# Streaming the high and low parts of a moving operand as one 512-column matmul in the feed-forward tiles of a two-layer transformer kernel

## The diff under test

In the seven products the high and the low part of x are one moving operand of 2 x 256 columns: one matmul of 512 columns with the high weight writes both results side by side into a pair of 256-column accumulators, and a matmul of 256 columns with the low weight adds to the first of the pair. The three matmuls of a triple are two. Each accumulator is twice as wide, so ScalarE's copies from PSUM (`gsum`, `usum`) and VectorE's gate and up rows take 1024 columns where they took 512. GpSimd, which had no work in these tiles, adds the two halves of each row (`fold`), and SiLU and the gated product wait for that. The four weight sums of VectorE become three (512, 512 and 1024 columns), and its third low part goes ahead of the gated product. `gsum` lies where the rotary tables were, so those are loaded behind the tiles of the block before.

```diff
 
-        usum = at("usum", [P, 4, HALF], F32, rb_at)
+        usum = at("usum", [P, 2, 2, HALF], F32, rb_at)
         T = [sb(f"tmp{i}", [P, S]) for i in range(4)]
+        cos_at = base[0]
         cosT = sb("cosT", [P, S])
         sinT = sb("sinT", [P, S])
+        gsum = at("gsum", [P, 2, 2, HALF], F32, cos_at)
         gains = sb("gains", [P, P])
         ident = sb("ident", [P, P])
...
         def tile_banks(j):
 
-            return acc[j], duo[j][:].rearrange("p (a s) -> p a s", s=HALF)
+            def pairs(bank):
+                return bank[:].rearrange("p (a l s) -> p a l s", l=2, s=HALF)
+
+            return pairs(acc[j])[:, 0], pairs(duo[j]), pairs(acc[2 + j])[:, 0]
...
+            def folds(st):
+
+                g0 = FAST * FFN_STAGE[st]
+
+                def fold(n, dst, sums):
+                    pool.wait_ge(rows_ready, n)
+                    g.tensor_tensor(dst[:].rearrange("p (a s) -> p a s", a=2), sums[:, :, 0], sums[:, :, 1], ALU.add
+                                    ).then_inc(folded, 1)
+
+                with pool.Fori(FS, KF) as f:
+                    n = 2 * (g0 + f - FS)
+                    fold(n + 1, T[0], gsum)
+                    fold(n + 2, T[2], usum)
+
...
@@ -798,19 +822,20 @@
 
                 def first_product(f, j):
                     act.wait_ge(prod_psum, 2 * (G0 + f - FS) + 1)
-                    s.activation(usum[:, 0], tile_banks(j)[0][:, half(0)], COPY).then_inc(copied, 1)
+                    s.activation(gsum[:, 0], tile_banks(j)[0], COPY).then_inc(copied, 1)
 
                 def outer_products(f, j):
                     act.wait_ge(unit_done, tile_unit(u, f) + 2)
-                    act.wait_ge(rows_ready, 2 * (G0 + f - FS))
-                    s.activation(usum[:, 2:4], tile_banks(j)[1][:, 2:4], COPY).then_inc(copied, 1)
+                    act.wait_ge(folded, 2 * (G0 + f - FS))
+                    s.activation(usum[:, 0], tile_banks(j)[2], COPY)
+                    s.activation(usum[:, 1], tile_banks(j)[1][:, 1], COPY).then_inc(copied, 1)
 
                 def running_sum(f, j):
                     act.wait_ge(prod_psum, 2 * (G0 + f - FS) + 2)
-                    s.activation(usum[:, 1], tile_banks(j)[0][:, half(0)], COPY).then_inc(copied, 1)
+                    s.activation(gsum[:, 1], tile_banks(j)[0], COPY).then_inc(copied, 1)
 
                 def fast_gate(f):
-                    act.wait_ge(rows_ready, 2 * (G0 + f - FS) + 1)
+                    act.wait_ge(folded, 2 * (G0 + f - FS) + 1)
                     gate(f, T[0][:])
...
@@ -1376,25 +1400,22 @@
                     dve.wait_ge(tx_hi, 4 * nth + i + 1)
                     v.tensor_tensor(tx[:, i, 1], tsum[:, i], f32(tx[:, i, 0]), ALU.subtract).then_inc(tx_lo, 1)
 
-                def outer_sums(w, g, slot, counts):
-
-                    for a in range(2):
-                        dve.wait_ge(raw_full[slot + a], counts[a])
+                def weight_sums(w, g, slot, counts):
+
+                    n, a, b = 3 * g, raw[:, slot], raw[:, slot + 1]
+                    for i in range(2):
+                        dve.wait_ge(raw_full[slot + i], counts[i])
+                    v.tensor_tensor(b[:, 0:KH], b[:, 0:KH], b[:, KH:KD], ALU.add).then_inc(ssum_ready, 1)
+                    dve.wait_ge(ssum_ready, n + 1)
                     dve.wait_ge(w_lo, w)
-                    v.tensor_tensor(ssum[:, UT:UT + KH], raw[:, slot, 0:KH], raw[:, slot + 1, 0:KH], ALU.subtract
+                    v.tensor_tensor(ssum[:, 0:KH], b[:, 0:KH], a[:, 0:KH], ALU.subtract).then_inc(ssum_ready, 1)
+                    dve.wait_ge(ssum_ready, n + 2)
+                    v.tensor_tensor(ssum[:, KH:3 * KH].rearrange("p (a k) n -> p a k n", a=2), raw[:, slot:slot + 2, KH:KD],
+                                    ssum[:, 0:KH].unsqueeze(1).broadcast_to([P, 2, KH, P]), ALU.subtract
                                     ).then_inc(ssum_ready, 1)
-                    dve.wait_ge(ssum_ready, 4 * g + 1)
-                    v.tensor_tensor(raw[:, slot + 1, 0:KH], raw[:, slot + 1, 0:KH], raw[:, slot + 1, KH:KD], ALU.add
-                                    ).then_inc(ssum_ready, 1)
-
-                def inner_sums(g, slot):
-
-                    dve.wait_ge(ssum_ready, 4 * g + 2)
-                    v.tensor_tensor(ssum[:, 0:KH], raw[:, slot + 1, 0:KH], raw[:, slot, 0:KH], ALU.subtract
-                                    ).then_inc(ssum_ready, 1)
-                    dve.wait_ge(ssum_ready, 4 * g + 3)
-                    v.tensor_tensor(ssum[:, KH:UT], raw[:, slot, KH:KD], ssum[:, 0:KH], ALU.subtract
-                                    ).then_inc(ssum_ready, 1)
+
...
                 w = tile_unit(u, FS)
-                outer_sums(w, G0, 0, counts_of(FS))
+                weight_sums(w, G0, 0, counts_of(FS))
                 plain(4)
                 tile_lo(w, 0, 0)
-                inner_sums(G0, 0)
                 tile_lo(w, 1, 0)
...
@@ -1434,31 +1451,28 @@
 
                     dve.wait_ge(unit_done, w + 3)
                     dve.wait_ge(copied, 3 * g + 3)
-                    v.tensor_tensor(T[0][:].rearrange("p (a s) -> p a s", a=2), banks[1][:, 0:4:3], usum[:, 0:2],
-                                    ALU.add).then_inc(rows_ready, 1)
+                    v.tensor_tensor(gsum[:], banks[1], gsum[:], ALU.add).then_inc(rows_ready, 1)
 
                 def up_row(f, w, g, banks):
 
                     dve.wait_ge(unit_done, w + 4)
                     dve.wait_ge(hid_ready, F0 + f)
-                    v.tensor_tensor(T[2][:].rearrange("p (a s) -> p a s", a=2),
-                                    banks[0][:, half(0)].unsqueeze(1).broadcast_to([P, 2, HALF]), usum[:, 2:4],
-                                    ALU.add).then_inc(rows_ready, 1)
+                    v.tensor_tensor(usum[:], banks[0].unsqueeze(1).broadcast_to([P, 2, 2, HALF]), usum[:], ALU.add
+                                    ).then_inc(rows_ready, 1)
 
                 def fast_gated(f, g, dst):
-                    dve.wait_ge(rows_ready, 2 * g + 2)
+                    dve.wait_ge(folded, 2 * g + 2)
                     gated(f, dst, T[2][:])
 
                 def fast(f, j, dst, counts):
                     w, g, banks, slot = tile_unit(u, f), G0 + f - FS, tile_banks(j), 2 * (1 - j)
-                    outer_sums(w + 4, g + 1, slot, counts)
-                    inner_sums(g + 1, slot)
+                    weight_sums(w + 4, g + 1, slot, counts)
                     tile_lo(w + 4, 0, slot)
                     tile_lo(w + 4, 1, slot)
                     gate_row(f, w, g, banks)
                     up_row(f, w, g, banks)
+                    tile_lo(w + 4, 2, slot)
                     fast_gated(f, g, dst)
-                    tile_lo(w + 4, 2, slot)
...
+            def paired(dst, slot, first, moving, start=True):
+
+                for k in range(KH):
+                    m = moving(k)
+                    w_h, w_l = wh[:, slot, first + k], wl[:, slot, first + k]
+                    t.matmul(dst, w_h, m, start=start and k == 0, stop=False, skip_group_check=True)
+                    ins = t.matmul(dst[:, 0], w_l, m[:, 0], start=False, stop=k == KH - 1, skip_group_check=True)
+                return ins
...
                 def quarter(i, j):
-                    return lambda k: (xg[:, 0, KH * i + k, half(j)], xg[:, 1, KH * i + k, half(j)])
+                    return lambda k: xg[:, :, KH * i + k, half(j)]
 
                 def xsum(i):
-                    return lambda k: (tx[:, i, 0, k], tx[:, i, 1, k])
+                    return lambda k: tx[:, i, :, k]
...
@@ -2041,22 +2064,22 @@
                     pe.wait_ge(hid_ready, KF * nth + f - 1)
                     pe.wait_ge(w_lo, w + 1)
                     x_wait(xb_lo, 1)
-                    tiles(running, 0, 0, KH, quarter(0, 0)).then_inc(prod_psum, 1)
+                    paired(running, 0, 0, quarter(0, 0)).then_inc(prod_psum, 1)
                     x_wait(xb_lo, 3)
-                    tiles(apart[:, 0], 0, KH, KH, quarter(1, 0)).then_inc(unit_done, 1)
+                    paired(apart[:, 0], 0, KH, quarter(1, 0)).then_inc(unit_done, 1)
                     pe.wait_ge(w_lo, w + 2)
                     x_wait(tx_lo, 2)
-                    tiles(apart[:, 2], 1, KH, KH, xsum(1))
-                    tiles(apart[:, 3], 1, 0, KH, xsum(0)).then_inc(unit_done, 1)
+                    paired(fourth, 1, KH, xsum(1))
+                    paired(apart[:, 1], 1, 0, xsum(0)).then_inc(unit_done, 1)
                     pe.wait_ge(w_lo, w + 4)
                     x_wait(tx_lo, 4)
                     pe.wait_ge(copied, 3 * g + 1)
-                    tiles(running, 2, 0, KH, xsum(2), start=False, onto=True).then_inc(prod_psum, 1)
+                    paired(running, 2, 0, xsum(2), False).then_inc(prod_psum, 1)
                     x_wait(xb_lo, 4)
                     pe.wait_ge(copied, 3 * g + 2)
```

(73 more changed lines are left out.)

## The computation

```python
D_MODEL = 1024
SEQ = 512
D_FF = ((8 * D_MODEL // 3 + 255) // 256) * 256   # 2816
...
def swiglu(h, w1, w3, w2):
    return (jax.nn.silu(h @ w1) * (h @ w3)) @ w2
...
    for l in range(DEPTH):
        x = x + 0.5 * rms_norm(swiglu(rms_norm(x, g[0]), ffn_w1[l, 0], ffn_w3[l, 0], ffn_w2[l, 0]), g[1])
        ...
        x = x + 0.5 * rms_norm(swiglu(rms_norm(x, g[4]), ffn_w1[l, 1], ffn_w3[l, 1], ffn_w2[l, 1]), g[5])
```

## Baseline

| | before |
|---|---|
| time, median of 3 (lowest to highest) | 1861.57 us (1861.51 to 1863.45) |
| profiled execution: its time, its span | 1861.66 us, 1859.7 us |
| TensorE matmul busy | 1842.6 us (99%), 12175 instructions |
| TensorE weight load busy | 1693.9 us (91%) |
| VectorE busy | 1318.0 us (71%) |
| ScalarE busy | 914.3 us (49%) |
| GpSimd busy | 53.6 us (3%), 51 instructions |
| DMA, mean data rate | 94 GB/s, 174.64 MB in all |
| chain that ended last | TensorE 85%, VectorE 9%, ScalarE 3% |

### Profiler output for the unedited kernel

The page is one execution under the profiler, slowest core; times in us unless marked ns, Lnnn a source line. Parts: engine busy times, 40 slices in busy tenths (PEclk is TensorE's granted clock), DMA queues, the critical chain, the costliest instruction groups (busy, mean ns, idle before and its releaser), DMA issues.

```text
span 1859.7 us, 31170 instructions
## 1 busy us (share of the span) xinstructions
PE 1842.6 (99%) x12175; PEld 1693.9 (91%) x12175; DVE 1318.0 (71%) x1742; ACT 914.3 (49%) x1386; POOL 53.6 (3%) x51
## 2 busy tenths in 40 slices
PE   8999999999999999999999999999999999999999
PEld 7899988988889899998898999989988898999888
DVE  6888862487656888882288888822888488888623
ACT  6455552355545545562255555622666464455522
POOL 0000000011100000000000000000000000000000
PEclk9999999999999999999999999999999999999999
DMA  6244343232223333333323343333221232343331
GB/s 183 80 113 113 91 115 102 79 90 72 77 57 102 91 91 106 97 104 106 108 57 108 91 113 104 102 98 104 63 63 57 69 91 84 99 112 105 109 102 47
DMA packets 339464, 174.64 MB, mean 94 GB/s; under 512 B 11070, under 2 KB 337836, under 8 KB 339372
## 3 DMA queue, kind: packets, MB, share of 16 engines
q1 hardware_dynamic: 338656, 172.25, 33.0%
q10 hardware_dynamic: 716, 1.11, 0.2%
HBM read 171.24 MB, written 2.10 MB: 93 GB/s over the span
## 4 chain that ended last, share of the span: by engine, by line
PE 85%; DVE 9%; ACT 3%; issue 2%; DMA 0%; POOL 0%; DVEq 0%; SPq 0%; ACTq 0%
PE acc L1881 19%; PE acc L1882 19%; PE acc L1883 19%; PE duo L1881 9%; PE duo L1883 9%; PE duo L1882 9%; DVE wl L1175 2%; DVE xg L1220 1%; DVE mx L1534 1%; PE acc L2147 1%; DVE probT L1555 1%; ACT prob L889 1%; DVE y L1240 1%; ACT wh L641 0%; DVE xT L1247 0%
## 5 line engine op out<-in xcount | busy, mean ns | idle before, releaser
L1881 PE MATMUL acc<-xg,wh 128*128 128x256 f32 (+1 forms) x1040 | 340.4, 327 | 2.4 <-DVE xg L1220 1.0
L1883 PE MATMUL acc<-xg,wl 128*128 128x256 f32 (+1 forms) x1040 | 336.9, 324 | 0.0
L1882 PE MATMUL acc<-xg,wh 128*128 128x256 f32 (+1 forms) x1040 | 336.8, 324 | 0.0
L1175 DVE TENSOR_TENSOR wl<-raw,wh 128x1024 fp32r<-128x1024 f32 (+2 forms) x198 | 228.9, 1168 | 126.5 <-ACT wh L641 126.2
L1882 PE MATMUL acc<-hT,wh 128*128 128x512 f32 (+1 forms) x704 | 255.2, 363 | 0.0
L1881 PE MATMUL acc<-hT,wh 128*128 128x512 f32 (+1 forms) x704 | 255.2, 363 | 0.0
L1883 PE MATMUL acc<-hT,wl 128*128 128x512 f32 (+1 forms) x704 | 255.2, 362 | 0.0
L641 ACT ACTIVATE wh<-raw 128x1024 fp32r<-128x1024 f32 (+2 forms) x198 | 194.4, 1011 | 116.4 <-PE acc L1883 71.8
L1881 PEld LDWEIGHTS acc<-xg,wh 128*128 128x128 f32 x1040 | 197.7, 190 | 20.5 <-issue 3.1
L1883 PEld LDWEIGHTS acc<-xg,wl 128*128 128x128 f32 x1040 | 197.7, 190 | 15.8
L1882 PEld LDWEIGHTS acc<-xg,wh 128*128 128x128 f32 x1040 | 197.9, 190 | 14.9
(11 more groups left out here) (283 smaller groups left out, 4175.6 us busy)
## 6 DMA issues: line engine op xcount, KB each, us to landing
raw<-in_ffn_w_dram SPq DMA_DIRECT2D x238, 512.0 KB, 4.2
raw<-in_ffn_w_dram SPq DMA_DIRECT2D x32, 384.0 KB, 3.4
raw<-in_moba_w_qkv_dram SPq DMA_DIRECT2D x24, 512.0 KB, 3.8
raw<-in_moba_w_o_dram SPq DMA_DIRECT2D x8, 512.0 KB, 3.8
raw<-in_mla_w_o_dram SPq DMA_DIRECT2D x8, 512.0 KB, 3.7
xin<-in_x_dram SPq DMA_DIRECT2D x4, 512.0 KB, 5.4
raw<-in_mla_w_dq_dram SPq DMA_DIRECT2D x4, 512.0 KB, 3.9
raw<-in_mla_w_uq_dram SPq DMA_DIRECT2D x8, 256.0 KB, 2.9
```

Of the source, the lines that this page charges most:

```text
L1175: v.tensor_tensor(wl[:, slot, 0:tiles], raw[:, slot, 0:tiles], f32(wh[:, slot, 0:tiles]), ALU.subtract).then_inc(w_lo, 1)
L1881: t.matmul(dst, w_h, m_h, start=start, stop=False, skip_group_check=onto)
L1882: t.matmul(dst, w_h, m_l, start=False, stop=False, skip_group_check=onto)
L1883: return t.matmul(dst, w_l, m_h, start=False, stop=stop, skip_group_check=onto)
```

## Forecast, written ahead of the run

The prediction took a loop through VectorE, GpSimd and ScalarE to bound the tiles at 12.4 us, above TensorE's 9.6: +2.35 us for 60 tiles, about +141 us on 1861.6, giving 2003 us, range 1970 to 2040.

## Timing with the edit

New time over old: 1.0739, so slower.

| | before | after |
|---|---|---|
| time, median | 1861.56 us | 1999.18 us (1997.98 to 2001.85) |
| ratio | | 1.0739, 95% interval 1.0720 to 1.0757 |
| profiled execution: its time, its span | 1861.66 us, 1859.7 us | 1998.60 us, 1996.8 us |
| mean granted TensorE clock | 1.00 | 0.979 |

A forecast was written before the change was run, and what follows sets the result against it.

The forecast's parts named there:

- That the loop would set the time, 12.4 us a tile: Seven-product tiles: the loop through VectorE, GpSimd and ScalarE takes 4.85 + 7.55 = 12.4 us, above TensorE's 9.6.
- The stretch from gate row to third low part: Loop's first part: gate row 1.22, fold 1.36, SiLU 0.63, high part 1.49, hand-overs 0.15: 4.85 us, from 2.99 before.
- The rest of the loop, from the third low part to the next gate row: VectorE's low parts and weight sums: 7.06 us, less about 0.2 fixed cost, plus 0.7 gated product: 7.55 us.
- The sum over 60 tiles, 141 us: Seven-product tiles except the last of each block: +2.35 us each, about +141 us in all.
- TensorE's own tile, 9.6 us: Seven-product tiles: 28 pairs of 0.342 us make 9.6 us of TensorE, for 10.05 before.
- the wider copies would fit into ScalarE's idle time: ScalarE's wider copies from PSUM in the tiles: they fit into its idle time; no size given.
- The strongest other side, 1852 us if fold and SiLU were hidden: Tiles: VectorE's own work sets the cycle, saving 60 x 0.15 us, about 1852 us; chance of faster 0.05.
- VectorE's own work: VectorE in a tile: about 9.9 us, setting the cycle if the fold and SiLU were hidden.
- the 18 ns that were expected for each three matmuls made two: TensorE's matmuls in the seven products: a pair costs 0.342 us where three matmuls cost 0.360.
- Hand-overs to GpSimd and contention: Loop through GpSimd: some 0.15 us of hand-overs; a slower fold beside VectorE's up row on the range's upper side.
- a fold slowed by VectorE's up row: GpSimd's fold beside VectorE's up row: may run slower than 1.36 us; held by the range's upper side, to 2040 us.
- The lower granted clock: TensorE: its granted clock may fall when it waits; held by the range's upper side, to 2040 us.

## Afterwards

### Why the prediction was right, and which terms of it were off

**The main cause.** The change puts GpSimd's fold of the gate row, and a gate row of 1024 columns instead of 512, into a loop between engines: VectorE's gate row, GpSimd's fold, ScalarE's SiLU, the third high part of the next tile (that of the weight sums, 1536 columns), which stands behind SiLU in ScalarE's program, and VectorE's third low part, which is made from it. VectorE does the rest of its work only behind that, the gated product included, and the next gate row last. Three things lengthen the loop: the fold with its hand-over by about 1.4 us, the wider gate row by 0.5 and the gated product, now behind the third low part, by 0.6. The tile went from 9.97 to 12.01 us in the first block, and TensorE waited for the third low part in 60 of 64 tiles, 78.5 us in all. No step of the loop waited for TensorE: in all 64 tiles the gate row waited for nothing, its fold for VectorE, SiLU for GpSimd and the third low part for ScalarE. Runs show the loop: with the fold made twice, on an engine idle for 9.4 us of each tile, the tile grew by 1.28 us and the time from 1999.2 to 2080.2 us; without the gate row's fold the tile was 10.81 us and the time 1923.7 us; with the gated product put back ahead of the third low part, into VectorE's wait, the tile was 11.41 us and the time 1959.4 us. With the third high part moved ahead of SiLU and the up row's fold left out (and with it what the low part of x adds to the up row), TensorE no longer waited for the third low part and the time was 1862.7 us, though all paired matmuls and wide copies were still there. The 0.5 us of the wider gate row is read from the traces (0.69 and 1.22 us); no run took it out alone.

**That the loop would set the time, 12.4 us a tile: right in kind, 0.4 us too long.** The stretch from gate row to third low part was put at 4.85 us and measured 4.82. The rest of the loop, from the third low part to the next gate row, was put at 7.55 us and measured 7.24. It was taken as the TensorE-bound tile before less the first stretch, but in such a tile VectorE waits for TensorE. In the first tiles before, VectorE has none of those waits and shows the loop's own time:

```profile
91.43 0.68 DVE L1437 TENSOR_TENSOR tmp<-duo,usum 128x512 f32<-128x512 f32 x1
...
94.26 1.76 DVE L1407 TENSOR_TENSOR wl<-ssum,wh 128x1536 fp32r<-128x1536 f32 x1 [0.61 <-ACT wh L775]
...
101.11 0.69 DVE L1437 TENSOR_TENSOR tmp<-duo,usum 128x512 f32<-128x512 f32 x1
```

That is 2.83 + 6.85 = 9.68 us, 0.4 us under TensorE's 10.08. Had the sum started from there, it would have given 2.83 + 0.53 (wider gate row) + 1.30 (fold) + 0.07 (its hand-over) = 4.73 us for the first stretch, 6.85 + 0.6 (gated product) - 0.2 (three sums for four, and closer starts) = 7.25 us for the rest: 12.0 us.

**The sum over 60 tiles, 141 us: 16 us too high, and a term of 13 us missing.** From the first to the last gate row the four blocks grew by 30.8, 31.4, 31.2 and 31.4 us, 124.8 in all. The ends of the blocks, left out of the sum, cost 3.6, 3.6, 3.5 and 1.9 us, 12.6 in all: the folds delay the last piece of the hidden rows, and TensorE waits 2.4 us for its low part; in three of the four its clock then fell too. The two errors nearly cancel: 137.6 us measured, 141 forecast. That the total was nearer than its terms was luck.

**TensorE's own tile, 9.6 us: mis-sized, though not on the path.** A pair, the 512-column matmul with the high weight and the 256-column one with the low weight, was put at 0.222 + 0.120 = 0.342 us. The 0.222 is a count, 90 matmuls of 512 columns in 20 us, and the first of the 90 had begun before the stretch. Their starts, from 254.81 to 274.99 us, give 20.18 / 89 = 0.227 us. That makes 0.347 us a pair, and so it was where nothing disturbed them in the kernel with the third high part first and the up row's fold left out. On average a pair took 0.355 us there, a tile 9.9 us, 0.15 us under the 10.08 before. The other 8 ns come with waits of TensorE's weight loads for one of the wider copies, 11.6 us in 50 waits. That the wider copies would fit into ScalarE's idle time was thus true of the loop, and not quite of TensorE.

**The strongest other side, 1852 us if fold and SiLU were hidden: too low.** With the third high part first and no up fold, the kernel took 1862.7 us, a ratio of 1.0003 (0.9993 to 1.0012). VectorE's own work, put at 9.9 us a tile, was 9.5 us (95.9 us busy in 100), so TensorE set the tile. The long waits were gone and it still won nothing: of the 18 ns that were expected for each three matmuls made two, 5 were there on average, 13 in undisturbed pairs. From the first to the last gate row the blocks won 5.5 us in all, and their ends gave 5.7 us back. The longer loop cost 137 us; the prize was 0.15 us a tile, and 0.4 us if nothing had disturbed the pairs.

**Hand-overs to GpSimd and contention: half foreseen.** The forecast allowed for a fold slowed by VectorE's up row. That didn't happen: 1.30 us beside it. But a fold beside VectorE's third low part took 2.80 us. In the kernel after, VectorE is waiting when the second fold runs, so this cost nothing there. It showed as soon as the third high part was moved ahead: 1947.5 us instead of the 1870 us that were expected then. With that fold left out as well it was 1862.7 us. It also bars the easy repair: reordering both ScalarE and VectorE gave 1954.3 us. A whole kernel that keeps both folds and is as fast as before wasn't found among these runs.

**The lower granted clock: it came, cost nothing in the loop and about 5 us at the ends of the blocks.** Three stretches of the kernel after (length; busy time and instructions of TensorE, its weight loads, VectorE, ScalarE and GpSimd; granted clock, DMA share, GB/s):

```profile
144.50:146.20 1.70, 0.04 (x1) 0.04 (x1) 1.70 (x2) 1.70 (x4) 0.00 (x0) 1.00 0.13 30
...
147.90:149.60 1.70, 1.70 (x7) 1.41 (x6) 1.67 (x3) 1.02 (x2) 0.00 (x0) 0.50 0.00 0
...
151.30:153.00 1.70, 1.70 (x12) 1.47 (x11) 1.70 (x3) 0.00 (x0) 0.20 (x1) 1.00 0.03 11
```

After waiting, TensorE ran for a few us at 0.50, that is at 1.2 instead of 2.4 GHz: 7 matmuls in 1.7 us for 12. Its next wait for the third low part was 0.38 us, where one tile later it was 1.71, so the loss came out of a wait. The tiles of the first block took 11.98 and 12.06 us in turn, with such a stretch in them or without.

Behind the last tile of a block TensorE sets the time again, and there it counts. The same 20 us of the next product in the first and in the fourth block:

```profile
280.00:300.00 20.00, 20.00 (x83) 16.34 (x82) 12.21 (x10) 7.53 (x10) 0.00 (x0) 0.92 0.43 124
...
1870.00:1890.00 20.00, 20.00 (x90) 16.57 (x89) 12.02 (x10) 7.34 (x10) 0.00 (x0) 1.00 0.46 135
```

The second and the third block have 83 matmuls too, at 0.91. Seven matmuls of 0.227 us are 1.6 us, which is the difference between the ends that cost 3.5 or 3.6 us and the one that cost 1.9. In three blocks that makes about 5 of the 137 us.

### What to carry to other kernels

When work is moved to an idle engine, look at what waits for it in program order behind the consumer, not at its idle time: here ScalarE's high part, which doesn't need the fold, stood behind SiLU, which does. To size such a loop, read it where nothing else binds (the first tiles, at 9.68 us), not in the steady state of the bottleneck. Take the rate of a stream from start to start: a count in a stretch can hold an instruction that began before it, and 90 in 20 us gave 0.222 us for 0.227. Before paying for a faster stream on TensorE, ask what is left of the gain when everything else is free: here 0.15 us of 10.

### What the runs showed of the hardware

- GpSimd's addition of 512 columns took 1.30 us alone and beside a VectorE addition with one operand from PSUM, but 2.80 us beside a VectorE subtraction of 1536 columns with both operands in SBUF, which itself took 1.94 instead of 1.76 us. Both together took 3.09 us, the sum of the two alone (3.06).
- A 512-column matmul whose moving operand is two runs of 256 columns, followed by one of 256 columns with another weight, took 0.347 us for the two where nothing disturbed them. From contiguous runs the two sizes were 0.227 and 0.120 us from start to start, together the same: the two runs cost nothing that shows here.
- The three matmuls of a triple, 768 columns, took 0.360 us, and the undisturbed pair, with the same 768 columns, 0.347 us: joining two matmuls into one saved 13 ns. Over 100 us of such pairs the average was 0.355 us, with the waits of weight loads for a copy from PSUM in it.
- After TensorE had waited 2.4 us at the end of a block, its granted clock fell to 0.50 for a few us in three blocks of four, and 20 us held 83 matmuls of 512 columns instead of 90.
